# Five small operations of a gated recurrence formed on GpSimd instead of VectorE

## The chip, the cores and the metric

One Trainium2 chip, all 8 cores. Each core runs the same program on its own tokens and nothing is exchanged between them. The metric is the device time of the slowest core in microseconds, median of the runs shown. On a core TensorE (PE) multiplies matrices, VectorE (DVE), ScalarE (ACT) and GpSimd (POOL) work element by element, and SyncE (SP) and GpSimd issue the loads.

## What is computed

One layer of a hybrid backbone, for context sequences and a denoising step: a norm with adaptive modulation, one wide input projection, two mixers whose outputs are merged by gates, an output projection, a SwiGLU feed-forward block and a last norm. The change lies in mixer A, a two-directional gated recurrence (HGRN2) with 4 heads of 128 x 128 state:

```
f = lb + (1 - lb) * sigmoid(zf);  logf = log f;  k = 1 - f
S_t = diag(f_t) S_{t-1} + k_t v_t^T;   o_t = S_t^T q_t       # once forward, once backward

# in chunks, b = cumsum(logf) within a chunk:
o_inter = (q * exp(b)) @ S
S_new   = exp(b_last) * S + (k * exp(b_last - b))^T v
```

The other mixer is a multi-scale average pooling minus the input, with its own small projection (items p1 and p2 below).

## The kernel before, in words

A core holds 1280 tokens, as ten chunks of 128 (NT = 10). Features lie on the partitions, tokens on the free axis, in three groups of 512, 512 and 256 tokens. The function plan() writes out one list, ORDER, of work items by hand; every engine walks through the same list, does its own part of each item, and meets the others by semaphores. So the place of an item in the list sets the order on every queue, and an instruction that waits holds back all that is behind it on its engine. PSUM banks are dealt out from three small pools along the same list: "u" (two banks: state updates and nm), "g" (three: pf, pq, tr, sc) and "o" (three: po, zp, p1, p2). A product has to wait until the last reader of its bank is done.

The items of one head hh, with a direction dr of 0 (forward) or 1 (backward):

- pf: gate columns, whose sigmoid ScalarE writes to SGt. gl: ScalarE takes the logarithm (LFt, L726), GpSimd forms the key k = 1 - f (kT, L1031). pq: the query columns, copied by ScalarE to q32.
- gs (VectorE, L850 on): a reduce over the first half of each chunk (h0c, L858), which centres the exponents on the middle of the chunk; for the backward direction also a copy of the last log gate of each chunk (lsv, L867); a correction of one column a chunk; the running sum by tensor_tensor_scan (BBt, L864 and L872). Beside them it forms lin, the logarithm of the factor with which a chunk's state comes in (ten columns: L862, and L874 and L877 with h1c as intermediate), where fneg cuts between sequences.
- ge: ScalarE writes exp of minus or plus BBt over LFt (L740), exp of lin to ein (L748), eout (L749), and then exp of BBt over itself (L753). VectorE multiplies the query with it (qT, L884) and forms mcol, the product of one chunk's factor out and the next one's factor in (nine columns, L887 and L889). GpSimd multiplies the key with LFt (L1037, "the key product").
- tr: TensorE transposes kT (L531), ScalarE copies the forward part to ktok (L761), VectorE the backward part. sc: scores within a chunk, masked by VectorE (L906). u and st: products ktok by v, and the running states Xb (L923 to L930), scaled by mcol; GpSimd scales them to sbf (L1054). end: GpSimd scales the final states (L1061), which SyncE stores.
- po and nm: the head's output from scores and states (L570 to L575); ScalarE squares it (L769), TensorE sums over features (L582), ScalarE takes the root; VectorE's L939 multiplies the output by it, which is the last read of po's bank, and L943 applies norm weight and gate.

The heads overlap: while the output of head hh is formed (po, nm), the gates of head hh + 1 go through gs and ge. For the later heads the list reads, with nx = hh + 1: gs (nx, 0), po (hh, 0), nm (hh, 0), po (hh, 1), gs (nx, 1), ge (nx, 0), nm (hh, 1), then pooling items, po (hh, 2), nm (hh, 2), ge (nx, 1). In head 0 to 1 the items between are zp (the pooling input, eight products a tile of 512 columns, L507, cast out by VectorE at L848 for even tiles and by ScalarE for odd ones); later they are p1 (L594 and L604, read by VectorE at L953) and p2 (L615). Below, "head 1" in a time means the gates of head 1.

VectorE's part of gs (nx, 1) and ge (nx, 0) thus stands ahead of L939 of nm (hh, 1) on its queue. On GpSimd's queue stand kT (L1031), end, weight loads (L1000, each behind TensorE's last use of the slot), then the key products.

Of the kernel before, what the change touches and what calls it, by code (L numbers as in the profile page):

```python
# [11 lines left out]
ALU = mybir.AluOpType  # L12
# [5 lines left out]
NT = 10  # L18
# [5 lines left out]
CH = 128  # L24
# [181 lines left out]
def build_nc():  # L206
# [39 lines left out]
    with stack:  # L246
# [80 lines left out]
        def sem(name):  # L327
            return stack.enter_context(nc.semaphore(name))
# [17 lines left out]
        v_ti, v_bb, v_lm, v_hs, v_mc, v_qq, v_kt, v_S = [  # L346
            sem("v_" + s) for s in ("ti", "bb", "lm", "hs", "mc", "qq", "kt", "S")]
# [3 lines left out]
        p_z, p_sq, p_kk, p_kd, p_sb, p_end = [sem("p_" + s) for s in ("z", "sq", "kk", "kd", "sb", "end")]  # L351

# [304 lines left out]
        def _(act):  # L657
# [4 lines left out]
            for it in ORDER:  # L662
# [72 lines left out]
                elif kind == "ge":  # L735
# [3 lines left out]
                    act.wait_ge(v_lm, 2 * hh + dr + 1)  # L739
                    act.activation(LFt[:, dr, 8:8 + T], BBt[:, dr, :], AF.Exp, bias=0.0,  # L740
                                   scale=-1.0 if dr == 0 else 1.0).then_inc(a_ex, 1)
                    if hh >= 1:
                        act.wait_ge(v_mc, 2 * hh)
# [3 lines left out]
                    last_of = BBt[:, 0, :].rearrange("p (c t) -> p c t", t=CH)[:, :, CH - 1]  # L747
                    act.activation(ein[:, dr, :], lin[:, dr, :], AF.Exp, bias=0.0, scale=1.0).then_inc(a_cs, 1)  # L748
# [58 lines left out]
        def _(dve):  # L807
# [8 lines left out]
            for it in ORDER:  # L816
# [33 lines left out]
                elif kind == "gs":  # L850
                    _, hh, dr = it
                    chunks = LFt[:, dr, 8:8 + T].rearrange("p (c t) -> p c t", t=CH)
                    last_of = BBt[:, dr, :].rearrange("p (c t) -> p c t", t=CH)[:, :, CH - 1]
                    dve.wait_ge(a_lf, 2 * hh + dr + 1)
                    if hh >= 1:
                        dve.wait_ge(v_qq, 2 * (hh - 1) + dr + 1)
                        dve.wait_ge(a_cs, 4 * (hh - 1) + 2 * (dr + 1))
                    dve.tensor_reduce(h0c[:, dr, :], chunks[:, :, 0:HALF], AX.X, ALU.add).then_inc(v_ti, 1)  # L858
                    if dr == 0:
                        dve.wait_ge(v_ti, 5 * hh + 1)  # L860
                        dve.tensor_tensor(chunks[:, :, 0], chunks[:, :, 0], h0c[:, 0, :], ALU.subtract).then_inc(v_ti, 1)
                        dve.tensor_tensor(lin[:, 0, :], h0c[:, 0, :], fneg[:, 0, :], ALU.add).then_inc(v_lm, 1)  # L862
# [3 lines left out]
                    else:  # L866
# [7 lines left out]
                        dve.tensor_tensor(h1c[:], lsv[:], fneg[:, 1, :], ALU.add).then_inc(v_hs, 1)  # L874
                        dve.wait_ge(v_bb, 2 * hh + 2)
                        dve.wait_ge(v_hs, hh + 1)
                        dve.tensor_tensor(lin[:, 1, :], h1c[:], last_of, ALU.add).then_inc(v_lm, 1)  # L877
                elif kind == "ge":
# [6 lines left out]
                    dve.wait_ge(a_cs, 4 * hh + 2 * dr + 2)  # L885
                    if dr == 0:
                        dve.tensor_tensor(mcol[:, 0, 1:NT], ein[:, 0, 1:NT], eout[:, 0, 0:NT - 1], ALU.mult).then_inc(v_mc, 1)  # L887
                    else:
                        dve.tensor_tensor(mcol[:, 1, 0:NT - 1], ein[:, 1, 0:NT - 1], eout[:, 1, 1:NT],  # L889
                                          ALU.mult).then_inc(v_mc, 1)  # L890
# [17 lines left out]
                elif kind == "st":  # L908
# [6 lines left out]
                    dve.wait_ge(v_mc, 2 * (hh + 1))  # L915
# [79 lines left out]
        def _(pool):  # L995
# [8 lines left out]
            for it in ORDER:  # L1004
# [28 lines left out]
                elif kind == "ge":  # L1033
                    _, hh, dr = it
                    pool.wait_ge(p_kk, 2 * hh + dr + 1)
                    pool.wait_ge(a_ex, 4 * hh + 2 * dr + 2)
                    pool.tensor_tensor(kT[:, dr, :], kT[:, dr, :], LFt[:, dr, 8:8 + T], ALU.mult).then_inc(p_kd, 1)  # L1037
                elif kind == "st":
# [189 lines left out]
```

## Time and profile before

| | |
|---|---|
| median of 3 runs | 835.3 us (832.93, 835.3, 835.47) |
| the profiled execution | 835.66 us, of which the span of its slowest core is 833.9 us |
| spans of the 8 cores in it | 821.1 to 833.9 us |
| busy: TensorE, VectorE, ScalarE, GpSimd | 79%, 37%, 26%, 18% of the span |
| the four heads | from about 90 to 335 us |
| after them (merge, projections, feed-forward) | TensorE busy in nearly every slice |

The page cuts the span into 40 equal slices of 21 us and prints the busy share of each in tenths. For TensorE the slices 6 to 16 read 9 9 8 6 9 4 8 8 2 7 5 for the stretch from about 104 to 334 us, with short and long gaps, and nearly all 9 from there to the end. A timeline row gives the start and the duration of an instruction (or of several that follow each other), and in brackets how long the engine stood idle before it and what released it. A duration includes the time in which an issued instruction stands still.

### The profile page before, as it was taken

The page shows a single profiled execution, that of the slowest core. Times are in us where ns is not written, and L with a number is a line of the kernel's source. Part 1 is how long each engine was busy: PE and PEld are TensorE (multiplying, and loading weights), DVE is VectorE, ACT ScalarE, POOL GpSimd, SP SyncE. Part 2 cuts the span into 40 slices and gives each one's busy share as a digit, 9 for nine tenths or more (in the row PEclk, how much of TensorE's full clock was granted, in tenths as well). Part 3 has the DMA queues.
Part 4 walks back from the last instruction along what each step waited for, and adds up shares of the span by engine and source line. Part 5 has one row for each costly group of instructions (what it writes and reads, how often), then busy time and mean ns, then how long its engine had stood idle before and what let it go on. Part 6 is the DMA issues. An engine that isn't in the chain of part 4 may idle for free.

```text
span 833.9 us, 11591 instructions; the slowest of 8 cores (821.1 to 833.9 us)
## 1 busy us (share of the span) xinstructions
PE 654.9 (79%) x3858; PEld 356.4 (43%) x3920; DVE 305.8 (37%) x494; ACT 220.5 (26%) x358; POOL 150.1 (18%) x161
## 2 busy tenths in 40 slices
PE   0235999869488275999999835999999999999951
PEld 0012555426245153455555402555555555555520
DVE  0025453654754751344435435222122221111127
ACT  0357552632545402322220027111111111000010
POOL 0000233424435440000000151000000000000053
PEclk9999998987668555899999957999999999999975
DMA  9991723602742845854242320222342223233206
GB/s 179 251 158 25 150 51 57 103 1 51 133 123 39 187 104 137 225 142 75 40 89 52 60 42 0 52 51 51 64 87 54 51 51 52 53 70 70 36 8 243
DMA packets 25656, 72.31 MB, mean 87 GB/s; under 512 B 3072, under 2 KB 12032, under 8 KB 21760
## 3 DMA queue, kind: packets, MB, share of 16 engines
q0 software_dynamic: 6912, 44.57, 31.1%
q1 hardware_dynamic: 18688, 27.01, 10.5%
q8 instruction: 34, 0.56, 0.3%
q14 instruction: 22, 0.18, 0.1%
HBM read 108.27 MB, written 7.86 MB: 139 GB/s over the span
## 4 chain that ended last, share of the span: by engine, by line
PE 71%; DVE 8%; ACT 5%; issue 5%; DMA 4%; SPq 3%; POOL 3%; DVEq 0%; ACTq 0%; POOLq 0%
PE ps L467 39%; PE ps L651 11%; PE ps L627 4%; PE ps L636 4%; PE ps L507 3%; SPq L1082 3%; DVE ntmp L842 3%; POOL sqb L1022 2%; DMA invb<-invc 2%; PE ps L495 2%; ACT hT L692 2%; PE ps L546 2%; DMA ring<-w_ada 2%; PE ps L544 2%; DVE xT L990 1%
## 5 line engine op out<-in xcount | busy, mean ns | idle before, releaser
L467 PE MATMUL ps<-hT,ring 128*128 128x512 bf16 (+1 forms) x1785 | 347.5, 354 | 13.6 <-ACT hT L692 9.6
L467 PEld LDWEIGHTS ps<-hT,ring 128*128 128x128 bf16 x1824 | 182.4, 101 | 173.2 <-issue 32.2
L651 PE MATMUL ps<-actT,ring 128*128 128x512 bf16 (+1 forms) x520 | 94.9, 343 | 0.4
L982 DVE TENSOR_TENSOR actT<-ps,ntmp 128x512 bf16<-128x512 f32 (+1 forms) x66 | 39.7, 602 | 147.0 <-PE ps L467 143.8
L802 ACT ACTIVATE ntmp<-ps 128x512 f32<-128x512 f32 (+1 forms) x66 | 34.7, 527 | 149.2 <-PE ps L467 148.3
L651 PEld LDWEIGHTS ps<-actT,ring 128*128 128x128 bf16 x528 | 51.7, 98 | 43.5
L495 PE MATMUL ps<-sqb,onesb 128*128 128x512 bf16 (+1 forms) x69 | 26.6, 537 | 54.1 <-POOL sqb L1022 38.2
L975 DVE SCALAR_TENSOR_TENSOR xT<-ps,modT,xT 128x512 f32<-128x512 f32 (+1 forms) x48 | 31.8, 662 | 97.5 <-PE ps L651 79.4
L963 DVE TENSOR_TENSOR m<-ps,sg 128x512 f32<-128x512 f32 (+1 forms) x48 | 28.9, 603 | 61.5 <-PE ps L627 55.8
L842 DVE SCALAR_TENSOR_TENSOR ntmp<-xT,G,rstd 128x512 f32<-128x512 f32 (+1 forms) x48 | 35.5, 781 | 32.1 <-ACT rstd L685 18.7
L481 PE MATMUL ps<-scT,ring 128*128 128x2 bf16 x384 | 12.0, 165 | 42.7 <-ACT scT L661 34.3
L793 ACT ACTIVATE sg<-ps 128x512 f32<-128x512 f32 (+1 forms) x48 | 25.2, 527 | 75.2 <-PE ps L467 75.2
L1022 POOL TENSOR_TENSOR sqb<-xT 128x2048 bf16<-128x2048 f32 (+1 forms) x12 | 37.3, 3105 | 37.9 <-PE ps L495 21.2
L682 ACT ACT_TABLE_LOAD x3 | 3.8, 1283 | 151.8 <-PE ps L495 151.8
L1037 POOL TENSOR_TENSOR kT<-kT,LFt 128x1280 bf16<-128x1280 bf16 x8 | 30.8, 3850 | 70.0 <-ACT BBt L753 70.0
L507 PE MATMUL ps<-ring,hT 128*128 128x512 bf16 x157 | 37.1, 391 | 7.8 <-DVE ntmp L939 4.3
L1000 POOL DMA_DIRECT2D ring<-wffin x11 | 5.9, 536 | 194.5 <-PE ps L467 160.9
L495 PEld LDWEIGHTS ps<-sqb,onesb 128*128 128x128 bf16 x72 | 7.8, 125 | 70.6 <-issue 69.6
L636 PE MATMUL ps<-mergedT,ring 128*128 128x512 bf16 (+1 forms) x188 | 34.4, 343 | 0.2
L1054 POOL TENSOR_SCALAR sbf<-Xb,eout,ein 128x128 bf16<-128x128 f32 x64 | 27.6, 444 | 34.3 <-DVE Xb L925 24.8
L692 ACT ACTIVATE hT<-ntmp,modT 128x512 bf16<-128x512 f32 (+1 forms) x48 | 29.4, 650 | 15.3 <-DVE ntmp L842 15.3
L481 PEld LDWEIGHTS ps<-scT,ring 128*128 128x128 bf16 x384 | 11.8, 101 | 44.9 <-issue 44.5
(109 smaller groups left out, 621.0 us busy)
## 6 DMA issues: line engine op xcount, KB each, us to landing
ring<-w_ada POOLq DMA_DIRECT2D x12, 1024.0 KB, 11.8
ring<-wffin POOLq DMA_DIRECT2D x11, 1024.0 KB, 8.0
xT<-x SPq DMA_DIRECT2D x8, 1024.0 KB, 13.0
ring<-w_mrg POOLq DMA_DIRECT2D x8, 768.0 KB, 7.0
ring<-wffout POOLq DMA_DIRECT2D x8, 704.0 KB, 6.2
y<-xT SPq DMA_DIRECT2D x8, 512.0 KB, 2.9
ring<-w_head POOLq DMA_DIRECT2D x4, 768.0 KB, 8.6
invb<-invc SPq DMA_DIRECT2D x4, 640.0 KB, 7.7
```

Of the source, the lines that this page charges most:

```text
L467: ins = pe.matmul(pt[:, 0:n], w[:, kc, :], hT[:, kc, t0:t0 + n], start=kc == 0, stop=kc == KC - 1)
L495: ins = pe.matmul(pt[:, 0:n], onesb[:], sqb[:, j, 0:n], start=hf == 0 and j == 0, stop=hf == 1 and j == 3)
L507: ins = pe.matmul(pt[:], hT[:, kc, i * 128:(i + 1) * 128], wv[:, kc, :], start=kc == 0, stop=kc == KC - 1)
L627: ins = pe.matmul(pt[:, 0:n], w[:, e, :], src[:, e, t0:t0 + n], start=e == 0, stop=e == 3)
L636: ins = pe.matmul(pt[:, 0:n], w[:, kc, (n2 % 4) * 128:(n2 % 4 + 1) * 128], mergedT[:, kc, t0:t0 + n], start=kc == 0, stop=kc == KC - 1)
L651: ins = pe.matmul(pt[:, 0:n], w[:, kc, :], actT[:, kc, t0:t0 + n], start=kc == 0, stop=kc == FC - 1)
L692: act.activation(hT[:, kc, t0:t0 + n], ntmp[:, kc % 2, 0:n], AF.Identity, bias=modT[:, 24 * layer + kc, g:g + 1], scale=1.0).then_inc(a_h, 1)
L802: act.activation(ntmp[:, N[it] % 2, 0:n], ps_of(it, 0)[:, 0:n], AF.Silu, bias=0.0, scale=1.0).then_inc(a_ff, 1)
L842: dve.scalar_tensor_tensor(ntmp[:, kc % 2, 0:n], xT[:, kc, t0:t0 + n], Gt[:, kc, g:g + 1], rstd[:, tg % 2, 0:n], ALU.mult, ALU.mult).then_ ...
L975: dve.scalar_tensor_tensor(xT[:, n2, t0:t0 + n], ps_of(it, 0)[:, 0:n], modT[:, c0 + n2, g:g + 1], xT[:, n2, t0:t0 + n], ALU.mult, ALU.add) ...
L982: dve.tensor_tensor(actT[:, j, t0:t0 + n], ps_of(it, 1)[:, 0:n], ntmp[:, N[it] % 2, 0:n], ALU.mult).then_inc(v_act, 1)
L1022: pool.tensor_tensor(sqb[:, :, 0:n], xs, xs, ALU.mult).then_inc(p_sq, 1)
```

## The change

lin of the forward direction moves from VectorE's gs to GpSimd's ge, ahead of the forward key product; h1c and lin of the backward direction move to GpSimd's ge of that direction, ahead of the backward key product, with a wait for VectorE's scan; both mcol move to GpSimd behind the backward key product, with a wait for ScalarE's factors and for the last state update of the head before. The key product now waits for the first exponential of its direction (a_ex at 4 hh + 2 dr + 1) and no longer for the second. On ScalarE the wait for lin stands ahead of ein instead of ahead of the first exponential. VectorE waits, before it overwrites h0c, until GpSimd has read it for the head before, and the states wait for GpSimd's mcol. The semaphores v_lm, v_hs and v_mc are replaced by p_lm, p_h1 and p_mc.

```
@@ -736,15 +736,15 @@
                     _, hh, dr = it
                     act.wait_ge(v_bb, 2 * hh + dr + 1)
                     act.wait_ge(a_lf, 2 * hh + dr + 1)
-                    act.wait_ge(v_lm, 2 * hh + dr + 1)
                     act.activation(LFt[:, dr, 8:8 + T], BBt[:, dr, :], AF.Exp, bias=0.0,
                                    scale=-1.0 if dr == 0 else 1.0).then_inc(a_ex, 1)
                     if hh >= 1:
-                        act.wait_ge(v_mc, 2 * hh)
+                        act.wait_ge(p_mc, 2 * hh)
                         act.wait_ge(v_S, 20 * hh)
                         act.wait_ge(p_sb, 18 * hh)
                         act.wait_ge(p_end, 2 * hh)
                     last_of = BBt[:, 0, :].rearrange("p (c t) -> p c t", t=CH)[:, :, CH - 1]
+                    act.wait_ge(p_lm, 2 * hh + dr + 1)
                     act.activation(ein[:, dr, :], lin[:, dr, :], AF.Exp, bias=0.0, scale=1.0).then_inc(a_cs, 1)
                     act.activation(eout[:, dr, :], last_of if dr == 0 else h0c[:, 1, :], AF.Exp, bias=0.0,
                                    scale=1.0).then_inc(a_cs, 1)
@@ -850,16 +850,15 @@
                 elif kind == "gs":
                     _, hh, dr = it
                     chunks = LFt[:, dr, 8:8 + T].rearrange("p (c t) -> p c t", t=CH)
-                    last_of = BBt[:, dr, :].rearrange("p (c t) -> p c t", t=CH)[:, :, CH - 1]
                     dve.wait_ge(a_lf, 2 * hh + dr + 1)
                     if hh >= 1:
                         dve.wait_ge(v_qq, 2 * (hh - 1) + dr + 1)
                         dve.wait_ge(a_cs, 4 * (hh - 1) + 2 * (dr + 1))
+                        dve.wait_ge(p_lm, 2 * (hh - 1) + dr + 1)
                     dve.tensor_reduce(h0c[:, dr, :], chunks[:, :, 0:HALF], AX.X, ALU.add).then_inc(v_ti, 1)
                     if dr == 0:
                         dve.wait_ge(v_ti, 5 * hh + 1)
                         dve.tensor_tensor(chunks[:, :, 0], chunks[:, :, 0], h0c[:, 0, :], ALU.subtract).then_inc(v_ti, 1)
-                        dve.tensor_tensor(lin[:, 0, :], h0c[:, 0, :], fneg[:, 0, :], ALU.add).then_inc(v_lm, 1)
                         dve.wait_ge(v_ti, 5 * hh + 2)
                         dve.tensor_tensor_scan(BBt[:, 0, :], rmask[:], LFt[:, 0, 8:8 + T], 0.0, ALU.mult,
                                                ALU.add).then_inc(v_bb, 1)
@@ -871,10 +870,6 @@
                         dve.wait_ge(v_ti, 5 * hh + 5)
                         dve.tensor_tensor_scan(BBt[:, 1, :], rmask[:], LFt[:, 1, 7:7 + T], 0.0, ALU.mult,
                                                ALU.add).then_inc(v_bb, 1)
-                        dve.tensor_tensor(h1c[:], lsv[:], fneg[:, 1, :], ALU.add).then_inc(v_hs, 1)
-                        dve.wait_ge(v_bb, 2 * hh + 2)
-                        dve.wait_ge(v_hs, hh + 1)
-                        dve.tensor_tensor(lin[:, 1, :], h1c[:], last_of, ALU.add).then_inc(v_lm, 1)
                 elif kind == "ge":
                     _, hh, dr = it
                     dve.wait_ge(a_q, 3 * (hh + 1))
@@ -882,12 +877,6 @@
                         dve.wait_ge(t_full, full(("po", hh - 2, 2), 0))
                     dve.wait_ge(a_ex, 4 * hh + 2 * dr + 2)
                     dve.tensor_tensor(qT[:, hh % 2, dr, :], q32[:], BBt[:, dr, :], ALU.mult).then_inc(v_qq, 1)
-                    dve.wait_ge(a_cs, 4 * hh + 2 * dr + 2)
-                    if dr == 0:
-                        dve.tensor_tensor(mcol[:, 0, 1:NT], ein[:, 0, 1:NT], eout[:, 0, 0:NT - 1], ALU.mult).then_inc(v_mc, 1)
-                    else:
-                        dve.tensor_tensor(mcol[:, 1, 0:NT - 1], ein[:, 1, 0:NT - 1], eout[:, 1, 1:NT],
-                                          ALU.mult).then_inc(v_mc, 1)
                 elif kind == "tr" and it[2] == 1:
                     _, hh, dr, part = it
                     i0, nt_ = 8 * part, (8 if part == 0 else 2)
@@ -912,7 +901,7 @@
                         dve.wait_ge(p_sb, 18 * hh)
                         dve.wait_ge(d_st[0], 16 * hh)
                         dve.wait_ge(d_st[1], 16 * hh)
-                    dve.wait_ge(v_mc, 2 * (hh + 1))
+                    dve.wait_ge(p_mc, 2 * (hh + 1))
                     for q, p in enumerate(GRP[g_]):
                         for dr in range(2):
                             c = p if dr == 0 else NT - 1 - p
@@ -1032,9 +1021,28 @@
                                            ALU.mult, ALU.add).then_inc(p_kk, 1)
                 elif kind == "ge":
                     _, hh, dr = it
+                    if hh >= 1:
+                        pool.wait_ge(a_cs, 4 * (hh - 1) + 2 * dr + 2)
+                    if dr == 0:
+                        pool.wait_ge(v_ti, 5 * hh + 1)
+                        pool.tensor_tensor(lin[:, 0, :], h0c[:, 0, :], fneg[:, 0, :], ALU.add).then_inc(p_lm, 1)
+                    else:
+                        pool.wait_ge(v_ti, 5 * hh + 4)
+                        pool.tensor_tensor(h1c[:], lsv[:], fneg[:, 1, :], ALU.add).then_inc(p_h1, 1)
+                        pool.wait_ge(v_bb, 2 * hh + 2)
+                        pool.wait_ge(p_h1, hh + 1)
+                        pool.tensor_tensor(lin[:, 1, :], h1c[:], BBt[:, 1, :].rearrange("p (c t) -> p c t", t=CH)[:, :, CH - 1],
+                                           ALU.add).then_inc(p_lm, 1)
                     pool.wait_ge(p_kk, 2 * hh + dr + 1)
-                    pool.wait_ge(a_ex, 4 * hh + 2 * dr + 2)
+                    pool.wait_ge(a_ex, 4 * hh + 2 * dr + 1)
                     pool.tensor_tensor(kT[:, dr, :], kT[:, dr, :], LFt[:, dr, 8:8 + T], ALU.mult).then_inc(p_kd, 1)
+                    if dr == 1:
+                        pool.wait_ge(a_cs, 4 * hh + 4)
+                        if hh >= 1:
+                            pool.wait_ge(v_S, 20 * hh)
+                        pool.tensor_tensor(mcol[:, 0, 1:NT], ein[:, 0, 1:NT], eout[:, 0, 0:NT - 1], ALU.mult).then_inc(p_mc, 1)
+                        pool.tensor_tensor(mcol[:, 1, 0:NT - 1], ein[:, 1, 0:NT - 1], eout[:, 1, 1:NT],
+                                           ALU.mult).then_inc(p_mc, 1)
                 elif kind == "st":
                     _, hh, g_ = it
                     pool.wait_ge(a_cs, 4 * (hh + 1))
```

## Rows read from the trace of the kernel before

**Rows 1.** Waits of TensorE, 120 to 335 us: line, releaser, us, times, longest

```profile
PE ps L594 <- DVE ntmp L939: 17.8, 2, 9.2
...
PE ps L507 <- DVE ntmp L939: 4.3, 1, 4.3
...
PE ps L507 <- DVE zpool L848: 3.2, 1, 3.2
PE ps L531 <- ACT ktok L761: 2.7, 3, 0.9
```

**Rows 2.** Timeline of VectorE, head 2: start us, us, what, times, idle before

```profile
213.34 0.82 DVE L858 TENSOR_REDUCE h0c<-LFt 128x10 f32<-128x640 f32 x1 [2.39 <-ACT LFt L726]
...
221.04 0.17 DVE L867 COPY lsv<-LFt 128x10 f32<-128x10 f32 x1
...
221.59 2.82 DVE L872 TENSOR_TENSOR_SCAN BBt<-rmask,LFt 128x1280 f32<-128x1280 bf16 x1
224.33 2.52 DVE L874 TENSOR_TENSOR h1c<-lsv,fneg 128x10 f32<-128x10 f32 x1
...
228.69 0.68 DVE L939 TENSOR_TENSOR ntmp<-ps,rstd 128x512 f32<-128x512 f32 x1
```

**Rows 3.** Timeline of GpSimd, head 2

```profile
212.39 2.47 POOL L1061 TENSOR_TENSOR Xb<-Xb,eout 128x640 f32<-128x640 f32 x2
...
221.97 4.86 POOL L1037 TENSOR_TENSOR kT<-kT,LFt 128x1280 bf16<-128x1280 bf16 x1 [5.87 <-ACT BBt L753]
```

**Rows 4.** Timeline of ScalarE, head 2

```profile
218.99 1.26 ACT L740 ACTIVATE LFt<-BBt 128x1280 f32<-128x1280 f32 x1
...
220.55 1.27 ACT L753 ACTIVATE BBt<-BBt 128x1280 f32<-128x1280 f32 x1
```

**Rows 5.** Timelines of VectorE and then GpSimd, head 1, first direction

```profile
164.65 2.82 DVE L872 TENSOR_TENSOR_SCAN BBt<-rmask,LFt 128x1280 f32<-128x1280 bf16 x1
...
170.20 1.49 DVE L884 TENSOR_TENSOR qT<-q,BBt 128x1280 bf16<-128x1280 f32 x1
...
171.68 0.69 DVE L939 TENSOR_TENSOR ntmp<-ps,rstd 128x512 f32<-128x512 f32 x1
...
167.13 2.76 POOL L1037 TENSOR_TENSOR kT<-kT,LFt 128x1280 bf16<-128x1280 bf16 x1 [11.04 <-ACT BBt L753]
```

**Rows 6.** Timelines of ScalarE, VectorE and GpSimd, head 1, second direction

```profile
178.04 1.26 ACT L740 ACTIVATE LFt<-BBt 128x1280 f32<-128x1280 f32 x1
...
180.97 1.49 DVE L884 TENSOR_TENSOR qT<-q,BBt 128x1280 bf16<-128x1280 f32 x1 [1.58 <-ACT BBt L753]
182.37 2.58 DVE L889 TENSOR_TENSOR mcol<-ein,eout 128x9 f32<-128x9 f32 x1
...
181.00 3.93 POOL L1037 TENSOR_TENSOR kT<-kT,LFt 128x1280 bf16<-128x1280 bf16 x1 [11.11 <-ACT BBt L753]
```

**Rows 7.** Timelines of VectorE, GpSimd and TensorE, head 3

```profile
280.55 0.68 DVE L939 TENSOR_TENSOR ntmp<-ps,rstd 128x512 f32<-128x512 f32 x1
...
288.92 3.94 POOL L1037 TENSOR_TENSOR kT<-kT,LFt 128x1280 bf16<-128x1280 bf16 x1 [10.23 <-ACT BBt L753]
...
293.00 1.23 PE L531 MATMUL ps<-identb,kT 128*128 128x128 bf16 x10 [1.31 <-POOL kT L1037]
```

**Rows 8.** Timelines of GpSimd and TensorE, head 0; a group of GpSimd by form

```profile
106.90 2.62 POOL L1037 TENSOR_TENSOR kT<-kT,LFt 128x1280 bf16<-128x1280 bf16 x1 [12.80 <-ACT BBt L753]
...
113.79 3.93 POOL L1037 TENSOR_TENSOR kT<-kT,LFt 128x1280 bf16<-128x1280 bf16 x1 [2.43 <-ACT BBt L753]
...
110.06 13.14 PE L467 MATMUL ps<-hT,ring 128*128 128x512 bf16 x72
...
L1054 POOL TENSOR_SCALAR sbf<-Xb,eout,ein 128x128 bf16<-128x128 f32 x64 | 27.7, 444 | 31.2 <-DVE Xb L925 23.8 <-DVE Xb L930 4.5 <-DVE Xb L923 2.7
```

**Rows 9.** Chain of work that ended last, 300 to 350 us

```profile
307.61 16.09 DMA invb<-invc
```

More of the change, by code:

```diff
@@ L345, in build_nc @@
             sem("v_" + s) for s in ("set", "lbd", "om", "mod", "G", "nt", "v", "zp")]
-        v_ti, v_bb, v_lm, v_hs, v_mc, v_qq, v_kt, v_S = [
-            sem("v_" + s) for s in ("ti", "bb", "lm", "hs", "mc", "qq", "kt", "S")]
+        v_ti, v_bb, v_qq, v_kt, v_S = [sem("v_" + s) for s in ("ti", "bb", "qq", "kt", "S")]
         v_sc, v_on, v_oa, v_pm, v_m, v_mg, v_act, v_res, v_fin = [
@@ L351, in build_nc @@
         p_z, p_sq, p_kk, p_kd, p_sb, p_end = [sem("p_" + s) for s in ("z", "sq", "kk", "kd", "sb", "end")]
+        p_lm, p_h1, p_mc = [sem("p_" + s) for s in ("lm", "h1", "mc")]
         ORDER_OF = {k: [it for it in ORDER if it[0] == k] for k in ("rms",)}
@@ L742, in _ @@
                     if hh >= 1:
-                        act.wait_ge(v_mc, 2 * hh)
+                        act.wait_ge(p_mc, 2 * hh)
                         act.wait_ge(v_S, 20 * hh)
@@ L873, in _ @@
                                                ALU.add).then_inc(v_bb, 1)
[L874 to L877, printed above, removed]
                 elif kind == "ge":
@@ L884, in _ @@
                     dve.tensor_tensor(qT[:, hh % 2, dr, :], q32[:], BBt[:, dr, :], ALU.mult).then_inc(v_qq, 1)
[L885 to L890, printed above, removed]
                 elif kind == "tr" and it[2] == 1:
@@ L914, in _ @@
                         dve.wait_ge(d_st[1], 16 * hh)
-                    dve.wait_ge(v_mc, 2 * (hh + 1))
+                    dve.wait_ge(p_mc, 2 * (hh + 1))
                     for q, p in enumerate(GRP[g_]):
@@ L1034, in _ @@
                     _, hh, dr = it
+                    if hh >= 1:
+                        pool.wait_ge(a_cs, 4 * (hh - 1) + 2 * dr + 2)
+                    if dr == 0:
+                        pool.wait_ge(v_ti, 5 * hh + 1)
+                        pool.tensor_tensor(lin[:, 0, :], h0c[:, 0, :], fneg[:, 0, :], ALU.add).then_inc(p_lm, 1)
+                    else:
+                        pool.wait_ge(v_ti, 5 * hh + 4)
+                        pool.tensor_tensor(h1c[:], lsv[:], fneg[:, 1, :], ALU.add).then_inc(p_h1, 1)
+                        pool.wait_ge(v_bb, 2 * hh + 2)
+                        pool.wait_ge(p_h1, hh + 1)
+                        pool.tensor_tensor(lin[:, 1, :], h1c[:], BBt[:, 1, :].rearrange("p (c t) -> p c t", t=CH)[:, :, CH - 1],
+                                           ALU.add).then_inc(p_lm, 1)
                     pool.wait_ge(p_kk, 2 * hh + dr + 1)
-                    pool.wait_ge(a_ex, 4 * hh + 2 * dr + 2)
+                    pool.wait_ge(a_ex, 4 * hh + 2 * dr + 1)
                     pool.tensor_tensor(kT[:, dr, :], kT[:, dr, :], LFt[:, dr, 8:8 + T], ALU.mult).then_inc(p_kd, 1)
+                    if dr == 1:
+                        pool.wait_ge(a_cs, 4 * hh + 4)
+                        if hh >= 1:
+                            pool.wait_ge(v_S, 20 * hh)
+                        pool.tensor_tensor(mcol[:, 0, 1:NT], ein[:, 0, 1:NT], eout[:, 0, 0:NT - 1], ALU.mult).then_inc(p_mc, 1)
+                        pool.tensor_tensor(mcol[:, 1, 0:NT - 1], ein[:, 1, 0:NT - 1], eout[:, 1, 1:NT],
+                                           ALU.mult).then_inc(p_mc, 1)
                 elif kind == "st":
```

5 lines of the change are left out of this document (2 added, 3 removed).

## The prediction

> **What bounds the kernel now.** I read the page first, for the busy shares and the slices: no engine but TensorE is near full, and that one stands still by tenths in the slices of the recurrence. The change touches only the recurrence, four heads between 90 and 300 us, so what counts is where TensorE stands still there. The waits of TensorE between 120 and 335 us show it [rows 1]: 17.8 us in two places (heads 2 and 3) and 4.3 us in one (head 1) until VectorE's normalising product (L939) has emptied a bank, and 3.2 us until VectorE's cast of zp (L848) has. In all of these VectorE is late because of its own queue, so I then read its timeline ahead of each.
>
> For head 2 that is [rows 2]: scan from 221.59 to 224.41, then the ten-column sum h1c, issued at 224.33 and done only at 226.85: 2.52 us, where the ten-column copy lsv ahead of it takes 0.17. GpSimd's timeline beside it [rows 3] says why: the key product kT was issued at 221.97 and took 4.86 us, to 226.83; alone it takes 2.62 (head 0, [rows 8]). It stood until the scan ended (224.41 + 2.42 = 226.83), and then h1c stood until it ended. So of a VectorE instruction with two SBUF inputs and a GpSimd product only one runs at a time, and the one that has been waiting goes first. A tensor_reduce is free of this: at 213.34 it took its usual 0.82 beside GpSimd's product of 212.39 to 214.86 [rows 2, 3]. The changed operations are thus cheap by themselves (about 0.17 us), and dear where they are issued behind a key product: h1c in heads 1 to 3, and mcol of the second direction in every head (2.58 us in head 1, [rows 6]).
>
> **The change, part by part.** The edits that have one answer: lin of the first direction (about 0.17 us, as lsv) leaves VectorE ahead of the scan; VectorE's copy of it on GpSimd comes due after the scan at the latest, several us before ScalarE's exponential reads it, so neither side moves TensorE. The first mcol leaves too; it is issued under the end of the query product and is worth about 0.1. The two mcol on GpSimd stand behind the second key product and are wanted only when the state updates start, some 10 us later in heads 1 to 3: nothing. Head 0: the second key product ends at 117.7 and its reader comes when TensorE has run zog without a gap to 123.2 [rows 8], so what is won or lost there is hidden; the cover is over 5 us. There the second h1c and lin stand behind a weight load on GpSimd's queue (it waits for the last v tile), which can delay ScalarE by some tenths; the same cover takes it. In heads 1 to 3 no load stands between the two directions. The added waits on VectorE (last use of lin) and on GpSimd (last use of the factors) are for events of the head before: nothing.
>
> The edit that matters most beside the move is the key product's own wait. It waited for both exponentials of its direction and now waits for the first alone. The lag from ScalarE's end to its start is 0.15 us (220.55 + 1.27 = 221.82, start 221.97, [rows 3, 4]).
>
> Head 1, first direction [rows 5]. The scan runs from 164.65 to 167.47 and the key product was issued at 167.13, on the second exponential; the first ends some 1.6 us earlier (as in head 1's other direction, below), so the key product is now issued inside the scan, stands until 167.47, and ends at 169.89 as before. The query product follows at once instead of at 170.20 (h1c and lin are gone), and the first mcol is gone: L939 at about 171.3 instead of 171.68. **0.35 us.** Low 0.3, high 0.5.
>
> Head 1, second direction [rows 6]. First exponential ends at 178.04 + 1.26 = 179.30; key product 179.45 to 182.07. The query product, which started at 180.97, must now stand until 182.07 and ends at about 183.5; mcol, which stood behind the key product until 184.95 with the cast next, is gone: the cast comes 1.4 us earlier. **1.4 us** of the 3.2 that TensorE waits. (The removed stall alone would be worth 2.45: the query product now pays 1.1 of it back.) Low 1.2, high 1.5.
>
> Head 2, first direction [rows 2 to 4]. First exponential ends at 220.25, key product 220.40 to 223.02, beside the reduce (free) but ahead of the copy lsv and of the scan. No row shows a copy beside a key product; the nearest, ten-column sums on VectorE, stand. If the copy stands too, it starts at 223.02, the scan 0.55 us behind it as now, 223.57 to 226.39, query product to 227.8: L939 at 227.8 instead of 228.69, 0.9 us. If it passes, only the scan stands, 223.02 to 225.84, and the gain is 1.4, less what h1c on GpSimd takes ahead of the query product. That price no row shows: GpSimd's smallest arithmetic is 0.44 us for 128 columns [rows 8], VectorE's ten columns 0.17, so 0 to 0.44. I take the standing copy, **0.9 us**, with 0.45 and 1.4 as ends. The Trainium skill (SBUF — State Buffer, Who interferes with whom) says that a copy in a two-port mode needs the ports shared with GpSimd, for the length of the instruction, and a tensor_reduce never does; by it the gain is the 0.9 and not the 1.4, and the copies passing in both heads would put the whole sum about 1 us higher. No row of this profile tests the copy.
>
> Head 3, first direction: the same pattern 51.86 us later (L939 at 280.55, [rows 7]). **0.9 us**, same ends.
>
> Second directions of heads 2 and 3. In head 2 TensorE has the next head's gate products to run and the waits name no key product there: nothing. In head 3 it waits 1.31 us at 293.00 for the key product of 288.92 to 292.86 [rows 7]. That product will now start about 1.55 us earlier after ScalarE (as in head 1) and without standing for the query product (another 1.3), so this wait goes. Late next is the bank that ScalarE's key copy must empty, a wait of 0.9 us at the same spot in the other heads [rows 1]. So between 0.4 and 1.3: **0.8 us**.
>
> Sum: 0.35 + 1.4 + 0.9 + 0.9 + 0.8 = **4.35 us**, all in series on TensorE's path. The profiled execution took 835.66 us (span 833.9 and 1.8 around it), which is 0.4 above the median of 835.3. 835.66 - 4.35 = 831.3; against the median 831.0. Lows sum to 2.8, highs to 6.1: 829.2 to 832.5.
>
> **Rivals.**
> A. The gain is swallowed by the last pool load. In head 3's tail the chain runs through the landing of invb, 16.09 us from issue [rows 9]; the spans of the cores, 821.1 to 833.9 for the same program, say how far such landings can differ. That load is issued behind the product that reads p1, so it should move with everything ahead of it; but if its landing is set by traffic that does not move, or falls otherwise, up to the whole 4.35 goes: 832.5 to 835.3, middle 834. Against: every load near it is also issued behind TensorE's progress. Chance 0.2.
> B. The order at a release is the other way: VectorE's next instruction goes before a GpSimd product that stands. Then in head 1 the query product runs at 167.45, and L939 follows at 169.0 instead of 171.7: 2.3 us more than summed, 828.7. Against it stands h1c, which lost just that race in three heads. Chance 0.08.
> C. Slower: the small GpSimd operations win the ports each time and are long. After each first-direction key product h1c and lin stand ready on GpSimd, and VectorE's query product with L939 behind it can have to stand for both, in heads 1, 2 and 3. Each costs TensorE its full length. Over 0.3% slower needs 4.35 + 2.5 = 6.9 us from six operations, 1.15 us each; at 1.3 us each it gives 839 (835.3 + 7.8 - 4.35). For it: GpSimd's ten-column price is unseen. Against: 0.44 us for 128 columns. The point from which it loses at all is 0.73 us each. Chance 0.06.
> D. The earlier wait doesn't do what it says: key products start no sooner in effect, since they stand for something anyway, and only the stalled ten-column operations go. Then head 1 gives 0.35 and the 2.45 above, heads 2 and 3 about 0.4 each (h1c and lin behind the key product), the tail nothing: 3.6 us, 832.0. For it: head 1's first direction is of this kind. Chance 0.06.
>
> **How the numbers follow.** Forecast 0.6, A 0.2, B 0.08, C 0.06, D 0.06. What a measurement of this kernel can tell from no change is 0.3%, 2.5 us, so faster means under 832.8. The forecast's own range lies inside it; with runs of before spread over 2.5 us, I leave a little of it outside. Faster: most of 0.6, B, and the shallow end of A: 0.70. Same: 0.23. Slower: C and bad luck in A, 0.07. The range goes from B's side, 828.0, to A's middle, 834.2.
>
> **What would show it.** Right: kT of every direction starts about 0.15 us after ScalarE's first exponential (inside the scan in heads 0 and 1), takes 2.6 us in the second directions, and no ten-column VectorE operation takes 2.5 us except possibly lsv in heads 2 and 3, which should take about 2; TensorE's waits for L939 fall from 22.1 to about 20 us in all, for L848 from 3.2 to 1.8, and for the key product to none. Query products of second directions get longer, to 2.5 us. h1c and lin on GpSimd take under 0.45 us where they don't stand. Wrong: a query product that stands behind h1c or lin by over half a us, L939 not earlier than before against the start of its head's scan, or invb landing later against its issue by more than 3 us.

## The result and the profile after

The changed kernel takes 829.31 us (median of 6 runs, 828.02 to 829.83) where the kernel before takes 834.32 (6 runs): 5.0 us less, a ratio of 0.994 with a 95% interval of 0.9924 to 0.9956. (The ratios here and below leave out the few executions in a slower state, of whichever kernel; the medians leave out none.) Its profiled execution took 828.97 us with a span of 827.2 on the slowest core. Lines of the file have moved: L939 is now L928 (the normalising product), L953 is L942, the query product L884 is L879 and the key product L1037 is L1038.

VectorE's timeline in head 2, first direction, to be read beside [rows 2]:

```profile
217.47 0.81 DVE L858 TENSOR_REDUCE h0c<-LFt 128x10 f32<-128x640 f32 x1
218.20 2.01 DVE L866 COPY lsv<-LFt 128x10 f32<-128x10 f32 x1
220.31 0.18 DVE L868 TENSOR_SCALAR LFt<-h0c 128x10 f32<-128x10 f32 x1
220.59 2.83 DVE L871 TENSOR_TENSOR_SCAN BBt<-rmask,LFt 128x1280 f32<-128x1280 bf16 x1
223.34 1.47 DVE L879 TENSOR_TENSOR qT<-q,BBt 128x1280 bf16<-128x1280 f32 x1
224.72 0.68 DVE L928 TENSOR_TENSOR ntmp<-ps,rstd 128x512 f32<-128x512 f32 x1
```

GpSimd's timeline of the same stretch, beside [rows 3]:

```profile
213.28 1.71 POOL L1028 TENSOR_TENSOR lin<-h0c,fneg 128x10 f32<-128x10 f32 x1
217.56 2.62 POOL L1038 TENSOR_TENSOR kT<-kT,LFt 128x1280 bf16<-128x1280 bf16 x1 [2.57 <-ACT ein L748]
220.65 2.77 POOL L1031 TENSOR_TENSOR h1c<-lsv,fneg 128x10 f32<-128x10 f32 x1 [0.47 <-DVE LFt L868]
223.62 1.25 POOL L1034 TENSOR_TENSOR lin<-h1c,BBt 128x10 f32<-128x10 f32 x1 [0.21 <-DVE BBt L871]
```

The key product runs unhindered for 2.62 us, from 217.56 to 220.18. The copy lsv, issued at 218.20, stands to its end: 2.01 us for what took 0.17. The scan follows at 220.59, the query product directly behind it, and L928 at 224.72, which is 7.25 us after the reduce began. Before it was 8.38, from this reduce to the 228.69 of [rows 2]:

```profile
220.31 0.81 DVE L858 TENSOR_REDUCE h0c<-LFt 128x10 f32<-128x640 f32 x1
```

The small operations have not become quick by moving. h1c takes 2.77 us on GpSimd, from 220.65 to the end of VectorE's scan, and lin 1.25, since the query product runs. The stalls have moved to an engine on which nobody waits for them. The Trainium skill (SBUF — State Buffer, Who interferes with whom) says that a VectorE copy in a two-port mode contends with GpSimd, and that whoever is issued first keeps the shared ports for its whole length. The 2.01 us of the copy, which was issued 0.64 us behind the key product and ended with it, agree.

Head 1, second direction, VectorE, then GpSimd, then TensorE, beside [rows 6]:

```profile
181.17 2.45 DVE L879 TENSOR_TENSOR qT<-q,BBt 128x1280 bf16<-128x1280 f32 x1 [1.57 <-ACT BBt L753]
183.55 1.27 DVE L848 CAST zpool<-ps 128x512 bf16<-128x512 f32 x2
...
179.65 2.63 POOL L1038 TENSOR_TENSOR kT<-kT,LFt 128x1280 bf16<-128x1280 bf16 x1 [7.61 <-ACT LFt L739]
182.23 1.46 POOL L1043 TENSOR_TENSOR mcol<-ein,eout 128x9 f32<-128x9 f32 x1
183.65 0.20 POOL L1044 TENSOR_TENSOR mcol<-ein,eout 128x9 f32<-128x9 f32 x1
...
184.37 1.89 PE L507 MATMUL ps<-ring,hT 128*128 128x512 bf16 x8 [1.77 <-DVE zpool L848]
```

The query product now stands for the key product (2.45 us instead of 1.49), the cast comes 2.38 us after its start instead of 3.91, and TensorE waits 1.77 us instead of 3.2. A nine-column product that nothing holds up takes 0.20 us on GpSimd. The last row, of TensorE, holds something that the sum did not: eight products in 1.89 us. In the kernel before the rows read, on core 0:

```profile
184.88 1.27 DVE L848 CAST zpool<-ps 128x512 bf16<-128x512 f32 x2
...
177.18 5.34 PE L507 MATMUL ps<-ring,hT 128*128 128x512 bf16 x24
185.71 3.42 PE L507 MATMUL ps<-ring,hT 128*128 128x512 bf16 x8 [3.18 <-DVE zpool L848]
```

TensorE, at 2.4 GHz up to there (24 products in 5.34 us), ran the eight products behind the wait of 3.18 us at 1.2 GHz. It did so at this place on 3 of 8 cores before and on none after. The mean granted clock of the whole stretch was 0.86 to 0.89 on the cores before, also on the five others, and 0.88 to 0.91 after. Core 7 of both kernels by stretches, from the first reduce of head 1 to that of head 2, and on to that of head 3. Columns: length, then busy time of TensorE, its weight loads, VectorE, ScalarE, GpSimd, then granted clock, DMA share, GB/s. First before:

```profile
154.05:213.42 59.37, 47.91 (x302) 25.56 (x301) 33.38 (x54) 23.45 (x38) 21.15 (x27) 0.89 0.22 43
213.42:265.30 51.88, 34.88 (x277) 20.78 (x276) 32.09 (x53) 22.43 (x36) 23.82 (x28) 0.74 0.47 103
```

and after:

```profile
154.37:210.56 56.19, 46.71 (x302) 25.23 (x301) 31.29 (x49) 23.44 (x38) 27.04 (x32) 0.91 0.23 45
210.56:261.29 50.73, 35.21 (x278) 20.86 (x277) 29.45 (x48) 22.32 (x36) 27.57 (x33) 0.73 0.50 106
```

Of the 3.2 us in the first stretch 0.5 and 1.5 are the two waits; the other 1.2 go with TensorE's busy time, 47.91 to 46.71 us, at a higher granted clock. The means of all eight cores say the same: the stretch went from 59.19 to 55.97 us, TensorE's busy time in it from 47.78 to 46.54. The stretch of head 2 gives 1.15 us on core 7 and 1.2 in the mean. The last one, from the first reduce of head 3 to the merge, can't be read so finely: on core 7 it went from 75.7 to 74.2 us, but from core to core it takes 70.1 to 79.3 us before and 68.0 to 76.5 after, with different waits for the last loads. TensorE's waits for the normalising product and the cast, to set beside [rows 1]:

```profile
PE ps L594 <- DVE ntmp L928: 15.5, 2, 8.0
...
PE ps L507 <- DVE ntmp L928: 3.8, 1, 3.8
...
PE ps L531 <- ACT ktok L761: 3.1, 4, 0.9
...
PE ps L507 <- DVE zpool L848: 1.8, 1, 1.8
```

The fourth wait for ktok is the one that took over from the key product in head 3.

### The profile page after: what moved, and what is told of

Same layout as the page of the kernel before. It is cut to its first block, busy times and chain, and to the rows that moved or that the text cites. A ratio compares the mean times of both kernels' runs of the same rounds, so it can differ in the third digit from the quotient of the medians.

```text
span 827.2 us, 11672 instructions; the slowest of 8 cores (816.0 to 827.2 us)
## 1 busy us (share of the span) xinstructions
PE 658.5 (80%) x3920; PEld 354.0 (43%) x3920; DVE 296.2 (36%) x474; ACT 219.8 (27%) x358; POOL 162.6 (20%) x181
## 3 DMA queue, kind: packets, MB, share of 16 engines
HBM read 108.27 MB, written 7.86 MB: 140 GB/s over the span
## 4 chain that ended last, share of the span: by engine, by line
PE 72%; DVE 6%; ACT 6%; issue 5%; DMA 4%; SPq 3%; POOL 2%; DVEq 0%; ACTq 0%; POOLq 0%
PE ps L467 40%; PE ps L651 12%; PE ps L636 4%; PE ps L627 4%; PE ps L507 4%; SPq L1090 3%; DVE ntmp L842 3%; POOL sqb L1011 2%; PE ps L495 2%; ACT hT L692 2%; DMA invb<-invc 2%; PE ps L546 2%; PE ps L544 2%; DMA ring<-w_ada 1%; DVE xT L979 1%
## 5 line engine op out<-in xcount | busy, mean ns | idle before, releaser
L467 PE MATMUL ps<-hT,ring 128*128 128x512 bf16 (+1 forms) x1824 | 353.3, 355 | 8.3 <-ACT hT L692 7.7
L481 PEld LDWEIGHTS ps<-scT,ring 128*128 128x128 bf16 x384 | 11.6, 101 | 48.1 <-issue 47.8
L1038 POOL TENSOR_TENSOR kT<-kT,LFt 128x1280 bf16<-128x1280 bf16 x8 | 23.6, 2954 | 42.1 <-ACT LFt L739 29.8
```

The source lines that it names most:

```text
L467: ins = pe.matmul(pt[:, 0:n], w[:, kc, :], hT[:, kc, t0:t0 + n], start=kc == 0, stop=kc == KC - 1)
```

## The experiments

Three measures are read from every profile, the same on all eight cores to 0.03 us: the time from the reduce of the second direction to the normalising product (L939 before) in heads 1, 2, 3, and from the start of head 1's second query product to the cast. Ratios are to the kernel before, timed on the same chip in the same session (e1 to e4, e5 to e8 and e9 to e12 ran together, on three chips). The medians of the kernel before in these sessions were 835.73, 837.05 and 837.08 us, so medians of different sessions are not to be subtracted.

| kernel | reduce to L939, heads 1, 2, 3 | qT to cast | median us | ratio (95%) |
|---|---|---|---|---|
| before | 8.31, 8.38, 8.38 | 3.91 | 834.32 | 1 |
| the change | 7.79, 7.25, 7.25 | 2.38 | 829.31 | 0.994 (0.9924 to 0.9956) |
| e1_early_only | 8.31, 7.86, 7.86 | 2.45 | 831.15 | 0.995 (0.9932 to 0.9967) |
| e2_mcol_only | 8.23, 8.30, 8.30 | 1.41 | 830.12 | 0.9943 (0.9923 to 0.9963) |
| e3_late_key | 7.79, 7.79, 7.79 | 1.41 | 830.0 | 0.994 (0.9922 to 0.9958) |
| e4_key_last | 5.40, 5.41, 5.41 | 1.41 | 820.5 | 0.9822 (0.9803 to 0.9841) |
| e5_before_key_last | 5.93, 6.01, 6.01 | 1.49 | 824.71 | 0.9857 (0.9836 to 0.9878) |
| e6_second_late | 7.79, 7.25, 7.25 | 1.41 | 829.77 | 0.9912 (0.9897 to 0.9927) |
| e7_lin_only | 7.88, 7.87, 7.87 | 3.92 | 835.85 | 0.9996 (0.9981 to 1.0012) |
| e8_gates_later | another order | - | 835.24 | 0.9986 (0.9973 to 0.9999) |
| e9_change_again | 7.79, 7.25, 7.25 | 2.38 | 829.74 | 0.9922 (0.9908 to 0.9936) |
| e10_before_key_last | 5.93, 6.01, 6.01 | 1.49 | 824.9 | 0.9864 (0.9848 to 0.988) |
| e11_key_last | 5.40, 5.41, 5.41 | 1.41 | 820.45 | 0.9809 (0.9791 to 0.9826) |
| e12_query_late | 4.02, 4.02, 4.02 | 1.41 | 818.01 | 0.9778 (0.9761 to 0.9795) |

### The parts of the change, one at a time

e1, the earlier wait alone:

```
# kernel before
-                    pool.wait_ge(a_ex, 4 * hh + 2 * dr + 2)
+                    pool.wait_ge(a_ex, 4 * hh + 2 * dr + 1)
```

> The kernel before with one edit: the key product waits for the first exponential of its direction alone; the small operations stay on VectorE. Theory (both edits take a stall off VectorE, and the earlier key product does most of it): second direction of head 1, key product 1.55 us sooner, query product stands to its end, cast of zp 1.35 us sooner and TensorE's idle time there short enough that its clock stays at 2.4 GHz (another 1.2 us); heads 2 and 3, from the reduce to L939 7.6 us instead of 8.38 (h1c and lin are back on VectorE behind the scan, 0.35 us, but unhindered); head 1, first direction unchanged at 8.31; the key product's wait in head 3 gone (0.75). In all about 4.5 us faster than before, ratio 0.9945. Rival (the move is what counts): under 2 us, ratio above 0.998.

Measured 0.995, as expected of the theory and far from the rival's 0.998. The cast is there at 2.45; heads 2 and 3 gave 0.5 instead of 0.8.

e2, both mcol on GpSimd, all else as before:

```
# kernel before, ge of VectorE
-                    if dr == 0:
-                        dve.tensor_tensor(mcol[:, 0, 1:NT], ein[:, 0, 1:NT], eout[:, 0, 0:NT - 1], ALU.mult).then_inc(v_mc, 1)
-                    else:
...
# ge of GpSimd, behind the key product
+                    if dr == 1:
+                        pool.wait_ge(a_cs, 4 * hh + 4)
+                        if hh >= 1:
+                            pool.wait_ge(v_S, 20 * hh)
+                        pool.tensor_tensor(mcol[:, 0, 1:NT], ein[:, 0, 1:NT], eout[:, 0, 0:NT - 1], ALU.mult).then_inc(p_mc, 1)
...
```

> The kernel before with only both mcol on GpSimd behind the second key product, which waits for both exponentials as before. Theory: only the second direction of head 1 gains, the cast of zp comes 2.45 us after nothing but the query product (start of query product to cast 1.4 instead of 3.9 us), and TensorE's clock stays up there (1.2 us); heads 2 and 3 from the reduce to L939 8.3 instead of 8.38; TensorE's wait for the key product in head 3 stays 1.3 us. In all 3.7 us, ratio 0.9955. Rival (the stall only moves, another wait takes its place): under 1 us.

Measured 0.9943, theory. The query product goes first and takes 1.49 us, the cast comes 1.41 us after its start, and on six of the eight cores one row shows the eight products behind it, in 1.89 us (on the other two the row is split).

e7, of the operations only lin and h1c on GpSimd, which is the changed kernel with the key product's old wait and both mcol in VectorE's ge again:

```
# changed kernel
-                    pool.wait_ge(a_ex, 4 * hh + 2 * dr + 1)
+                    pool.wait_ge(a_ex, 4 * hh + 2 * dr + 2)
...
-                        pool.tensor_tensor(mcol[:, 0, 1:NT], ein[:, 0, 1:NT], eout[:, 0, 0:NT - 1], ALU.mult).then_inc(p_mc, 1)
...
+                        dve.tensor_tensor(mcol[:, 0, 1:NT], ein[:, 0, 1:NT], eout[:, 0, 0:NT - 1], ALU.mult).then_inc(v_mc, 1)
```

> The kernel before with only lin and h1c on GpSimd; both mcol stay on VectorE and the key product waits for both exponentials. Theory: from the reduce to L939 7.9 us in each of heads 1 to 3 instead of 8.3 and 8.38 (0.4 to 0.5 each); query product to cast in head 1 3.9 us as before, so TensorE waits 3.2 us there and its clock falls behind it as before; 1.3 us in all, ratio 0.9985. Rival (moving h1c takes a stall of 2.5 us off the path in each of three heads, as its row reads): 7 us, ratio 0.991.

Measured 0.9996, interval 0.9981 to 1.0012: the theory, not the 7 us of the rival. The row of h1c that reads 2.52 us [rows 2] is worth 0.5 at most, because the query product behind it needs the key product's end as much as h1c did. The place of the cast in head 1 is as it was (3.92 us). TensorE waits 3.3 us there on five of the eight cores and runs the eight products behind it at 1.2 GHz (core 2 below); on the other three the wait is 1.2 to 3.1 us and the products take 1.89:

```profile
187.56 3.28 PE L508 MATMUL ps<-ring,hT 128*128 128x512 bf16 x8 [3.31 <-DVE zpool L849]
```

e3, the change without the earlier wait:

```
# changed kernel
-                    pool.wait_ge(a_ex, 4 * hh + 2 * dr + 1)
+                    pool.wait_ge(a_ex, 4 * hh + 2 * dr + 2)
```

> The changed kernel with one edit: the key product waits for both exponentials again. Theory: from the reduce to L939 7.8 us in head 1 as with the change, and about 7.9 in heads 2 and 3 instead of 7.25 (the key product stands to the end of the scan and the query product behind it); start of the second query product of head 1 to the cast 1.4 us instead of 2.38, since the query product goes first; the wait of 1.3 us for the key product in head 3 is back. Against the changed kernel 1.0 us gained, 1.3 and 0.75 lost: ratio to before 0.9955, about 1 us slower than the change. Rival (the earlier wait was the whole of it): no faster than the kernel before.

Measured 0.994, the same as the change to what can be resolved (the expected 1 us is not). The places came out as expected: 7.79 instead of 7.25 in heads 2 and 3, 1.41 instead of 2.38 in head 1. The rival, that the earlier wait was the whole of it, fell.

e6, the change with only its dear spot mended:

```
# changed kernel, ahead of the key product
+                    if dr == 1 and hh == 1:
+                        pool.wait_ge(v_qq, 2 * hh + 2)
```

> The changed kernel with one edit: in the second direction of head 1 the key product waits until the query product is done. Theory: start of the query product to the cast 1.4 us instead of 2.38, TensorE's wait for the cast 0.8 instead of 1.8; all else as with the change; 1.0 us faster than the change, ratio to before 0.993. Rival (TensorE's clock or a later wait takes it back): as the change to within 0.3 us.

The place does as expected (1.41, and TensorE waits 0.8 us there). The gain of 1 us isn't resolved: its median, 829.77, is that of the change, while its ratio of 0.9912 is 0.1% below that of e9.

e1 and e2 alone give 0.5 and 0.57%, together (with lin) 0.6 to 0.8%. They don't add. Head 1's stretch shows why; the figures are means of the eight cores, in us. The second column is how much shorter its two places of the table above became, together.

| kernel | two places shorter by | stretch | shorter by | TensorE busy in it | less by | granted clock |
|---|---|---|---|---|---|---|
| before | - | 59.19 | - | 47.78 | - | 0.87 |
| e7 | 0.42 | 59.01 | 0.18 | 48.44 | -0.66 | 0.85 |
| e1 | 1.46 | 56.35 | 2.84 | 46.33 | 1.45 | 0.89 |
| e2 | 2.58 | 55.98 | 3.21 | 47.07 | 0.71 | 0.88 |
| the change | 2.05 | 55.97 | 3.22 | 46.54 | 1.24 | 0.90 |
| e3 | 3.02 | 55.30 | 3.89 | 46.97 | 0.81 | 0.88 |
| e6 | 3.02 | 55.34 | 3.85 | 46.99 | 0.79 | 0.88 |

The stretch gains what its places gain and what TensorE's busy time loses, to within 0.1 us (0.4 in e7). The products are the same in all seven kernels, and the granted clock rises as their time falls (only e1 and the change are out of order, by 0.01). Of the place of the cast e1 takes 1.46 us, e2 2.50, and the change, where the early key product is in the way of the query product, 1.53. The clock then gives 0.7 to 1.4 us, once, and not more where the place is shorter. In e7, with that place untouched, TensorE was busy for 0.66 us longer, more than the 0.42 gained.

### The key product behind VectorE's urgent work

All this says that VectorE is held up by a key product that nobody needs for another 10 us. So it was put last.

```
# changed kernel, ahead of the key product
+                    if dr == 0 and hh >= 1:
+                        pool.wait_ge(v_oa, N[("nm", hh - 1, 1)])
+                    if dr == 1 and hh == 1:
+                        pool.wait_ge(v_qq, 2 * hh + 2)
```

> The changed kernel with the key product behind VectorE's urgent work: in the first direction of heads 1 to 3 it waits until VectorE has done the normalising product and the gating behind it (v_oa of the head before), in the second direction of head 1 until the query product is done. Theory (what delays TensorE is that a key product of 2.6 us holds VectorE up, whatever small operation it meets): from the reduce to L939 about 5.6 us in heads 1 to 3 instead of 7.8, 7.25, 7.25, and query product to cast 1.4 in head 1. Another 2.2 + 1.6 + 1.6 + 1.0 us, less what TensorE then waits for elsewhere: 823.5 us, ratio 0.987. Rival: the late key product of the first direction delays the transposes or the next exponentials, and the gain stays under 2 us against the change.

Measured 0.9822, better than the 0.987 expected. Beside the change on one chip (e11 and e9 below) it is 1.9% against 0.8%, about two and a half times the gain. VectorE and GpSimd in head 2 (core 2):

```profile
211.72 0.81 DVE L858 TENSOR_REDUCE h0c<-LFt 128x10 f32<-128x640 f32 x1
212.45 0.16 DVE L866 COPY lsv<-LFt 128x10 f32<-128x10 f32 x1
...
213.00 2.82 DVE L871 TENSOR_TENSOR_SCAN BBt<-rmask,LFt 128x1280 f32<-128x1280 bf16 x1
215.74 1.47 DVE L879 TENSOR_TENSOR qT<-q,BBt 128x1280 bf16<-128x1280 f32 x1
217.13 0.68 DVE L928 TENSOR_TENSOR ntmp<-ps,rstd 128x512 f32<-128x512 f32 x1
...
219.18 2.62 POOL L1042 TENSOR_TENSOR kT<-kT,LFt 128x1280 bf16<-128x1280 bf16 x1 [9.93 <-DVE oaT L932]
```

Nothing stands any more between the reduce and L928.

e5, and e10 as its repetition beside e11 (which is e4 again) and e9 (the change again): the same waits, but every small operation back on VectorE.

```
# kernel before
-                    pool.wait_ge(a_ex, 4 * hh + 2 * dr + 2)
+                    pool.wait_ge(a_ex, 4 * hh + 2 * dr + 1)
+                    if dr == 0 and hh >= 1:
+                        pool.wait_ge(v_oa, N[("nm", hh - 1, 1)])
+                    if dr == 1 and hh == 1:
+                        pool.wait_ge(v_qq, 2 * hh + 2)
```

> The kernel before, all small operations on VectorE, with only the key product's waits as in the run before this call (first exponential; behind the gating product of the head before in the first direction of heads 1 to 3; behind the query product in the second direction of head 1). Theory (only what stands in VectorE's way counts, and ten columns cost 0.17 us wherever they are formed): from the reduce to L939 5.8 us in heads 1 to 3, 0.4 more than with the moved operations; query product to cast 1.5; ratio to before 0.984, under 2 us behind the same waits with the moved operations. Rival (the move is worth something by itself): 4 us or more behind, ratio 0.987 or more.

> The changed kernel unaltered, beside the next three on one chip, so that they can be compared. Theory: as on record, ratio to before 0.994; from the reduce to L939 7.8, 7.25 and 7.25 us in heads 1 to 3.

> The kernel before with only the late key product (as e5), again, beside the moved operations with the same late key product. Theory: 1.7 us slower than that one (6.0 instead of 5.4 us from the reduce to L939 in three heads), and 7 to 8 us faster than the whole change: ratio to before 0.985. Rival (the moved operations matter by themselves): 4 us or more behind it.

> The changed kernel with the late key product (as e4), again on one chip with the two before. Theory: ratio to before 0.982 to 0.983.

The change repeated gave 0.9922 where 0.994 was expected, e11 0.9809 where 0.982 to 0.983 was, and e10 0.9864 where 0.985 was; the places came out as before. Without any operation moved, the late key product gives 0.9864, against 0.9922 for the whole change on the same chip (e5, on another chip, 0.9857): the waits of the key product are worth more than the move. But the rival was right about the rest. The moved operations bring another 4.4 us on top (824.9 to 820.45), not the 1.7 that the three places hold (6.0 to 5.4). The stretches show part of the other 2.7. From head 2 to head 3 they take 50.2 to 50.6 us against 48.3 to 49.5, 1.6 less in the mean where the place gives 0.6, and TensorE's busy time in them is 0.8 less. In head 1's the mean is 1.2 less where the places give 0.6, with 0.6 less of busy time. On core 0 sixteen products of gate columns between the state updates of head 2 take 5.93 us in e10 (from 244.08) and 4.58 in e11 (from 241.82): TensorE ran a larger part of them at 1.2 GHz. So TensorE's busy time in the two stretches holds about half of the 2.7. Why its clock returned later, and what the rest is, these runs don't show.

### Two other orders

e8 moved more work behind the urgent reads by changing ORDER:

```
-        order += [("po", hh, 1), ("gs", nx, 1), ("ge", nx, 0), ("nm", hh, 1)]
+        order += [("po", hh, 1), ("nm", hh, 1), ("ge", nx, 0)]
...
-        order += [("po", hh, 2), ("nm", hh, 2), ("ge", nx, 1)]
+        order += [("po", hh, 2), ("nm", hh, 2), ("gs", nx, 1)]
```

In head 1 ge of the second direction follows two zp tiles later, elsewhere at once.

> The changed kernel with the late key product of the first direction and a new order: ge of the first direction behind nm (hh, 1), gs of the second direction behind nm (hh, 2), and for head 1 ge of the second direction between the pooling tiles. Theory: VectorE has neither scan nor query product ahead of the urgent L939, which then waits for ScalarE's root alone, some 2 us after the reduce's old place; TensorE's two waits of 6.2 us for it fall to about 1.5 us each, and a wait of 1 to 2 us for the key product comes at the transposes. Against the late key product alone another 5 to 8 us: about 814 us, ratio 0.975. Rival (the second direction becomes late and TensorE waits at the transposes instead): no faster than 820.

Measured 0.9986: the rival, and worse than it. TensorE's waits (lines shifted by two):

```profile
PE ps L572 <- DVE pmT L944: 12.3, 3, 5.4
...
PE ps L483 <- ACT obT L787: 9.9, 2, 7.8
...
PE ps L533 <- POOL kT L1044: 4.3, 1, 4.3
...
PE ps L596 <- DVE ntmp L930: 3.4, 2, 1.7
```

The wait for the normalising product fell to 3.4 us as planned, from 15.5 with the change. In its place TensorE waits for pmT, which now stood behind a query product, for obT, which on ScalarE stood behind exponentials that wait for the late scan, and for the key product.

e12 kept the scans where they were and moved only the first query product (and its key product) out of the way:

```
-        order += [("po", hh, 1), ("gs", nx, 1), ("ge", nx, 0), ("nm", hh, 1)]
+        order += [("po", hh, 1), ("gs", nx, 1), ("nm", hh, 1)]
...
+                        if hh >= 2:
+                            pool.wait_ge(v_qq, 2 * hh + 1)
```

In head 1 ge of the first direction follows directly, in heads 2 and 3 behind the p1 items; the wait stands behind the first of e4's.

> The changed kernel with the late key product, and the first direction's query product moved behind the urgent reads too: nm (hh, 1) ahead of ge of the first direction, which in heads 2 and 3 also stands behind the p1 items; there the key product follows the query product. The scans and ge of the second direction keep their places (what made the last order lose). Theory: from the reduce to L939 3.95 us instead of 5.4 in heads 1 to 3, TensorE's waits for it 1.4 us shorter each, nothing late at the transposes: 4 us faster than the late key product alone, ratio 0.977. Rival (the query product is then late for something, as pmT in the last order): no faster than with the late key product.

Measured 818.01 us, 0.9778: 2.4 us faster than e11, with 4.02 us at each of the three places. It is the fastest of the kernels, 11.7 us under the change, and short of the expected 4 us. In its waits one for obT in head 3 has grown from 2.2 to 3.9 us, which would account for it.

## Why the prediction was right, and where it was not

The forecast was 831.0 us against a median of 835.3, 4.3 less; measured are 829.31 against 834.32, 5.0 less, inside the range. Part of that nearness is luck. The five places of the sum came to 5.06 us, 0.7 more than the 4.35 forecast; the clock, which the sum left out, gave another 1.2; and the spans of the eight profiled cores fell by 6.4 us in the mean (828.2 to 821.9), while the slowest core, which is the metric, depends on how long its last loads take. On another chip the change gave 0.9922, some 6.5 us of 837.

- The reading that only one of the two engines runs at a time, first come first served, held at every place shown here. Rival B (VectorE goes first) fell: in head 1 the key product, issued at 165.93, ran when the scan ended, and the query product behind it took 3.85 us.
- Head 1, first direction: 0.35 forecast, 0.52 measured, a few hundredths outside its bounds of 0.3 to 0.5.
- Head 1, second direction: 1.4 forecast, 1.53 measured (3.91 to 2.38). That the removed stall would be worth 2.45 by itself and that the query product pays 1.1 of it back is what e2 and e6 show (1.41).
- Heads 2 and 3: 0.9 forecast on a standing copy; the copy stood, and 1.13 came out. The key product ended 2.7 us after the reduce began, as worked out, but the scan began 0.41 us behind it, not 0.55, and L928 started under the query product's end.
- Head 3's transposes: 0.8 forecast. From the start of the transposes to the first masked score before (290.46 to 295.65 on core 0) and after (285.35 to 289.79 on core 7) 0.75 went; the key product isn't waited for and ktok is, as said.
- The step that failed is the sum's silence on TensorE's clock. It priced each wait at its length. Head 1's stretch gave 3.2 us where its two terms hold 2.0; the other 1.2 are busy time of the same products, which ran at a higher granted clock (0.90 instead of 0.87 in the mean). (The last stretch varies by 9 us from core to core, too much to set against its terms of 1.9 us.)
- TensorE's waits for the normalising product were to fall from 22.1 to about 20 us; they fell to 19.3.
- Rival A (the last pool load) did not swallow it: on the slowest core invb took 15.34 us from its issue where it had taken 16.09, and it was issued 5.0 us earlier, as all else. Rival C has its price now: 0.20 us for an operation that doesn't stand, far from the 0.73 at which it would decide; those that stood (1.25 to 2.77 us) did so on GpSimd, and VectorE's query product did not wait for them. Rival D said that key products would start no sooner in effect. They did: e3, without the earlier wait, has 7.79 us where the change has 7.25, and the wait for the key product in head 3. But it also has 1.41 where the change has 2.38, and kept all of the gain that can be resolved, so the earlier wait, as the change has it, is worth nothing measurable beside the rest. (D's time of 832.0 was reckoned from the profiled execution; from the median, as the others are, its 3.6 us give 831.7.)

## What to carry to other kernels

Where two engines can't run at once, a long row of the profile is often short work that stands. Find what it stands for, and ask which of the two is wanted first. Here the cheap remedy was a wait that holds the long, unhurried operation back: alone 1.4% against the 0.8% of the change on the same chip, with the moved operations 1.9%. And price a stall by what is next in the queue, not by its own row: the 2.5 us row of h1c was worth 0.5.

## What was not expected of the hardware

A stall can have a second price in TensorE's clock: on three cores a wait of 3.2 us was followed by eight products in 3.42 us, and after the change, with waits of 1.8 us or less, they took 1.89 on every core. But this price can't be read at one place alone. Five of the eight cores before showed 1.89 there too, behind waits as long (3.0 to 3.2 us), and their stretch was as long as that of the others (59.0 to 59.4 us), with as much busy time (47.2 to 48.1 us on all eight). On those five the score products just behind slowed, from a pair every 0.28 us to one every 0.36, after some five pairs; on the other three cores only after fifteen, as after the change on most. Nor does it grow with the stall: cutting the place by 1.5 us gave 1.2 to 1.4 us of clock, cutting it by 2.5 gave 0.7 to 0.8.
